# Block 1's slots and both first gathers ahead of most scatters, the low-part wait of the gates moved, and two output weight tiles split and used in the merge stage

### What is the reference?

```python
proj = hn @ w_in[l]
b_g, c_g, u, q, k, v, f_logit, ga, gb = jnp.split(proj, split_at, axis=-1)
y_a = short_gated_conv(b_g, c_g, u, conv_w[l]) @ w_conv_out[l]
...
attn = forgetting_attention(q, k, v, f_logit + b_forget[l], q_norm_g[l], k_norm_g[l])
y_b = attn @ w_att_out[l]
y = (jax.nn.sigmoid(ga) * y_a + jax.nn.sigmoid(gb) * y_b) @ w_merge_out[l]
h = h + y
h = h + hierarchical_moe(rms_norm(h, norm2_g[l]), ...)
```

```python
order = jnp.argsort(eid)
pcounts = (counts + MOE_BLOCK - 1) // MOE_BLOCK * MOE_BLOCK
dest = pstart[s_eid] + jnp.arange(A, dtype=jnp.int32) - start[s_eid]
slot_tok = jnp.full((P,), N, jnp.int32).at[dest].set(tok[order])
...
h = jax.nn.silu(xb @ w_gate[e]) * (xb @ w_up[e])
return h @ w_down[e]
```

### Which lines change?

Four edits: the wait for the convolution's low parts goes below the first product of the gates. Two tiles of `w_merge_out` are split in the merge stage, into places that are free by then, and PE runs their products for the first 256 tokens at the stage's end (the residual stage still splits all eight tiles, and leaves out these products for those tokens). In `experts`, DVE works out `dest` ahead of the table, then block 1's slots, and only then the low parts of x and of the UP weights; PE finds block 1's slots ahead of its first product. POOL gathers block 1's x (all 128 rows) after 6 of the 16 scatters, where it came after 10 before, and without waiting for the table.

```diff
-            pe.wait_ge(conv_lo, KT)
             with pe.Fori(0, KT) as m:
                 pe.wait_ge(evac[0], m + 9)
                 ring.product(pe, 3 * m + 24, 0, hT, out_of[0], tokens)
+                pe.wait_ge(conv_lo, KT)
                 pe.wait_ge(evac[1], m + 9)
@@ merge @@
+EARLY = 2
+class EarlyOutput:
+    def __init__(self, mem, sem):
+        at = ((106496, 110592), (98304, 102400))
+        self.hi = [mem.at(f"rs_ehi{k}", at[k][0], [P, D], F32R) for k in range(EARLY)]
+        self.lo = [mem.at(f"rs_elo{k}", at[k][1], [P, D], F32R) for k in range(EARLY)]
...
+            act.wait_ge(ring.used, KT + 1)
+            act.wait_ge(w_o_quarters[1][0], 16)
+            for k in range(EARLY):
+                act.activation(w_o_early.hi[k][:], w_o_quarters[0][0][:, k, :], ACT.Copy).then_inc(w_o_early.hi_done, 1)
             merged_hi(KT - 1)
...
+            for k in range(EARLY):
+                dve.wait_ge(w_o_early.hi_done, k + 1)
+                dve.tensor_tensor(w_o_early.lo[k][:], w_o_quarters[0][0][:, k, :], f32(w_o_early.hi[k][:]),
+                                  ALU.subtract).then_inc(w_o_early.lo_done, 1)
             merged_lo(KT - 1, 1, KT // 2 - 1)
...
+            pe.wait_ge(w_o_early.lo_done, EARLY)
+            pe.wait_ge(lo_done, KT - 1)
+            for k in range(EARLY):
+                for t in range(2):
+                    rows = slice(t * P, (t + 1) * P)
+                    for c in halves:
+                        split3(pe, py[t][:, c], m_hi[:, k, rows], m_lo[:, k, rows], w_o_early.hi[k][:, c],
+                               w_o_early.lo[k][:, c], k == 0, False)
@@ Router.casts @@
+        self.link(dve, dve.tensor_scalar(self.next_slot[:], self.slot[:], float(P), None, ALU.add))
@@ residual @@
-            product((0, 1))
+            product((0, 1), range(EARLY, KT))
@@ experts, POOL @@
                     pool.wait_ge(dest_done, 1)
-                    scatter_tokens(pool, io, dest, pay, range(5), scattered)
-                    pool.wait_ge(x_clear, 1)
-                    pool.wait_ge(tab_in, 16)
-                if left:
+                    scatter_tokens(pool, io, dest, pay, range(3), scattered)
+                    pool.wait_ge(tokens_done, 2)
+                    pool.indirect_dma_start(
+                        x_sb[1][:], None, io["xn"],
+                        bass.IndirectOffsetOnAxis(ap=slot_in[1][:, 0:1], axis=0)).then_inc(x_in, 16)
+                elif left:
                     load_x(b + 1, 1 - par)
                 if early(b, 1):
-                    scatter_tokens(pool, io, dest, pay, range(5, NB), scattered)
+                    scatter_tokens(pool, io, dest, pay, range(3, NB), scattered)
                     pool.wait_ge(scattered, 16 * 2 * NB)
@@ experts, DVE @@
+            dve.wait_ge(e4_done, 1)
+            link(dve.tensor_reduce(gsum[:], e4[:], AX.X, ALU.add))
+            dve.wait_ge(em_done, 1)
+            link(dve.scalar_tensor_tensor(out=w1[:], in0=em[:], scalar=1.0, in1=gsum[:], op0=ALU.add, op1=ALU.mult))
+            link(dve.reciprocal(weights[:, 0], w1[:]))
+            link(dve.tensor_tensor(weights[:, 1], weights[:, 0], em[:], ALU.mult))
             slot_token(0)
+            link(dve.tensor_tensor(pos[:], pos[:], bst128[:].unsqueeze(2).to_broadcast([P, NE, NB]), ALU.add))
+            for c, oh in enumerate((router.oh1, router.oh2)):
+                link(dve.tensor_tensor(hit[:], oh[:], pos[:].rearrange("p e b -> p b e"), ALU.mult))
+                link(dve.tensor_reduce(destf[:, c, :], hit[:], AX.X, ALU.add))
+            dve.tensor_copy(dest[:], destf[:]).then_inc(dest_done, 1)
...
             dve.tensor_copy(tabi[:], tabf[:]).then_inc(tab_done, 1)
...
-            tiles.split_lo(dve, UP, 0)
...
-            dve.tensor_copy(dest[:], destf[:]).then_inc(dest_done, 1)
-            x_split(0, 0)
-            tiles.split_lo(dve, UP, 1)
-            link(dve.tensor_scalar(router.slot[:], router.slot[:], float(P), None, ALU.add))
             for c in range(2):
                 for t in range(NB):
-                    dve.tensor_scalar(hit_second[:, NB * c + t, :], router.slot[:], destf[:, c, t:t + 1], None,
+                    dve.tensor_scalar(hit_second[:, NB * c + t, :], router.next_slot[:], destf[:, c, t:t + 1], None,
                                       ALU.is_equal).then_inc(hits, 1)
-            dve.memset(x_sb[1][:], 0.0).then_inc(x_clear, 1)
             slot_token(1)
+            x_split(0, 0)
+            tiles.split_lo(dve, UP, 0)
+            tiles.split_lo(dve, UP, 1)
@@ experts, PE @@
                 if early(b, 1):
                     turn_x(0, 0)
+                    pe.wait_ge(hits, 3 * NB)
+                    for n in range(2 * NB):
+                        last = pe.matmul(p_route[:, 2:4], hit_second[:, n, :], router.pair[:, n % NB, :],
+                                         start=(n == 0), stop=(n == 2 * NB - 1))
+                    last.then_inc(counted, 1)
                 pe.wait_ge(xlo_done, b + 1)
...
                 half(GATE, 1, b, par, x, [p_gate[:]])
-                if early(b, 1):
-                    pe.wait_ge(hits, 3 * NB)
-                    for n in range(2 * NB):
-                        last = pe.matmul(p_route[:, 2:4], hit_second[:, n, :], router.pair[:, n % NB, :],
-                                         start=(n == 0), stop=(n == 2 * NB - 1))
-                    last.then_inc(counted, 1)
                 half(UP, 0, b, par, x, [p_up[:]])
```

More of the change, by code:

```diff
@@ L1103, in _, with merge @@
                                 ks=range(KT - 1))
-def merge(nc, mem, sem, ctx, io, aT, mT, ring, first_out, w_o_quarters):
+EARLY = 2
[4 more added lines that the diff above has]
+        self.lo = [mem.at(f"rs_elo{k}", at[k][1], [P, D], F32R) for k in range(EARLY)]
+        self.hi_done, self.lo_done = sem("rs_ehi_done"), sem("rs_elo_done")
+def merge(nc, mem, sem, ctx, io, aT, mT, ring, first_out, w_o_quarters, w_o_early, py):
     m_hi, m_lo = mT
@@ L1238 @@
     W = 2 ** 100
-    CASTS, PICK = 11, 20
+    CASTS, PICK = 12, 20
     PICKED = CASTS + NB // 2 * PICK
@@ L1259, in __init__ @@
         self.before, self.slot, self.pair = tile("before", P), tile("slot", P), tile("pair", NB, 2)
+        self.next_slot = tile("next_slot", P)
         self.pidx, self.pidx128, self.spare_f, self.minus_spare = (
@@ L1345, in pick, with residual @@
         link(dve.tensor_tensor(self.dm[:, tiles], self.m2[:], self.m1[:], ALU.subtract))
-def residual(nc, mem, sem, ctx, io, mT, x2, logits, retired, first_raw, acc_stored, router, first_block):
+def residual(nc, mem, sem, ctx, io, mT, x2, logits, retired, first_raw, acc_stored, router, first_block, py, turn_out):
     m_hi, m_lo = mT
@@ L1370, in residual @@
     ident = io["ident"]
-    py = [ctx.enter_context(nc.psum_tensor(f"rs_y{i}", [P, D], F32)) for i in range(2)]
-    pT = ctx.enter_context(nc.psum_tensor("rs_T", [P, KT, P], F32))
+    pT = turn_out[:, :].rearrange("p (k q) -> p k q", k=KT)
     pl = ctx.enter_context(nc.psum_tensor("rs_l", [P, BANK], F32))
@@ L1648, in experts @@
              "h_done", "h_turned", "h_hi", "h_lo", "y_done", "stored", "y_free", "passed", "pool_passed",
-             "token_in", "x_clear", "acc_out")
+             "token_in", "acc_out")
     (x_in, gate_done, up_done, down_done, x_turned, xhi_done, xlo_done, silu_done,
      h_done, h_turned, hhi_done, hlo_done, y_done, stored, y_free, passed, pool_passed,
-     token_in, x_clear, acc_out) = (
+     token_in, acc_out) = (
         sem("ex_" + n) for n in names)
@@ L1757, in load_x @@
             def load_x(b, par):
[L1759 to L1764, removed]
+                gate(pool, x_turned, b - 1, pool_passed)
+                gate(pool, token_in, 16 * b - 16, pool_passed)
                 move_rows(pool, b, lambda n: pool.indirect_dma_start(
@@ L2133, in program @@
                         [sem(f"rs_raw_in{i}") for i in range(4)])
+        w_o_early = EarlyOutput(mem, sem)
+        py_stages = ExitStack()
+        py = [py_stages.enter_context(nc.psum_tensor(f"rs_y{i}", [P, D], F32)) for i in range(2)]
         with ExitStack() as c:
-            merge(nc, mem, sem, c, io, (a_hi, a_lo), (m_hi, m_lo), merge_units, merge_out, w_o_quarters)
-        both_stages.close()
+            merge(nc, mem, sem, c, io, (a_hi, a_lo), (m_hi, m_lo), merge_units, merge_out, w_o_quarters, w_o_early, py)
         if upto < 5:
@@ L2143, in program @@
         with ExitStack() as c:
-            residual(nc, mem, sem, c, io, (m_hi, m_lo), x2, logits, first, w_o_quarters, acc_stored, router, expert_tiles)
+            residual(nc, mem, sem, c, io, (m_hi, m_lo), x2, logits, first, w_o_quarters, acc_stored, router, expert_tiles, py,
+                     merge_out)
+        py_stages.close()
+        both_stages.close()
         retired.close()
```

### Where does the old version spend its time?

One profiled execution on the slowest core, in us unless ns is written; L12 is line 12 of the kernel. 1 busy time (PEld: TensorE's weight loads), 2 busy tenths in 40 slices (PEclk: granted clock), 3 DMA queues, 4 the chain that ended last, 5 costly groups with the idle time before them and its releaser, 6 DMA issues. The chain is left out here.

```text
span 2109.5 us, 26753 instructions
## 1 busy us (share of the span) xinstructions
PE 1992.9 (94%) x9580; PEld 1612.0 (76%) x9580; DVE 1094.2 (52%) x1264; ACT 879.5 (42%) x1013; POOL 207.3 (10%) x235
## 2 busy tenths in 40 slices
PE   6999999999989999999999999896699999999995
PEld 5999997888868877756666678675588878888874
DVE  5333221111124442146666654456698888889883
ACT  5211112122123332224444442213287777778772
POOL 0000000000000000000000000000422232222221
PEclk9999999999999999989999999997699999999998
DMA  6733435434316656122323224335699999999994
GB/s 136 75 48 42 50 50 57 83 73 86 76 53 160 160 121 152 31 62 62 93 72 83 62 73 166 134 129 199 195 383 384 386 384 380 379 380 382 382 381 145
DMA packets 132000, 356.00 MB, mean 169 GB/s; under 512 B 16737, under 2 KB 75154, under 8 KB 107298
## 3 DMA queue, kind: packets, MB, share of 16 engines
q1 hardware_dynamic: 114530, 301.47, 46.5%
q0 software_dynamic: 17408, 53.70, 9.5%
HBM read 306.04 MB, written 53.29 MB: 170 GB/s over the span
## 5 line engine op out<-in xcount | busy, mean ns | idle before, releaser
L1880 DVE TENSOR_TENSOR ex_wlo<-ex_raw,ex_whi 128x2048 fp32r<-128x2048 f32 x188 | 421.9, 2287 | 68.4 <-ACT ex_whi L1813 68.0
L1813 ACT ACTIVATE ex_whi<-ex_raw 128x2048 fp32r<-128x2048 f32 x186 | 351.1, 1914 | 8.7 <-PE ex_pgate L90 7.3
L332 PE MATMUL cm_o<-h_hi,cm_wlo 128*128 128x342 f32 (+1 forms) x768 | 203.0, 359 | 4.9 <-DVE c_lo L514 4.2
L332 PE MATMUL cm_o<-h_lo,cm_whi 128*128 128x342 f32 (+1 forms) x768 | 201.1, 356 | 0.0
L332 PE MATMUL cm_o<-h_hi,cm_whi 128*128 128x342 f32 (+1 forms) x768 | 200.4, 356 | 0.0
L1076 PE MATMUL at_o<-at_pt,vx 128*128 128x512 f32 (+4 forms) x448 | 180.5, 484 | 0.0
L907 ACT ACTIVATE at_pt<-at_st 128x512 f32<-128x512 f32 (+4 forms) x224 | 101.1, 451 | 189.7 <-PE at_st L1062 148.8
L794 PE MATMUL qk_mm<-qk_wlo,h_hi 128*128 128x512 f32 (+1 forms) x416 | 167.3, 402 | 9.0 <-DVE qk_wlo L677 9.0
L322 DVE TENSOR_TENSOR cm_wlo<-cm_raw,cm_whi 128x1024 fp32r<-128x1024 f32 x48 | 58.6, 1222 | 215.5 <-ACT cm_whi L318 214.4
L795 PE MATMUL qk_mm<-qk_whi,h_lo 128*128 128x512 f32 (+1 forms) x416 | 165.3, 397 | 0.0
L796 PE MATMUL qk_mm<-qk_whi,h_hi 128*128 128x512 f32 (+1 forms) x416 | 164.1, 394 | 0.0
(11 more groups left out here) (304 smaller groups left out, 3653.1 us busy)
## 6 DMA issues: line engine op xcount, KB each, us to landing
ex_raw<-in_w_exp_gate_dram SPq DMA_DIRECT2D x64, 1024.0 KB, 14.1
ex_raw<-in_w_exp_up_dram SPq DMA_DIRECT2D x64, 1024.0 KB, 13.9
ex_raw<-in_w_exp_down_dram SPq DMA_DIRECT2D x64, 1024.0 KB, 14.3
cm_raw<-in_w_in_dram SPq DMA_DIRECT2D x40, 512.0 KB, 8.1
qk_raw<-in_w_in_dram SPq DMA_DIRECT2D x12, 1024.0 KB, 8.5
at_ka<-ka_scratch SPq DMA_DIRECT2D x32, 260.0 KB
qa_scratch<-qk_t POOLq DMA_DIRECT2D x8, 1024.0 KB, 13.3
at_qa<-qa_scratch SPq DMA_DIRECT2D x16, 512.0 KB
```

Source lines behind the costliest of these rows:

```text
L332: last = pe.matmul(out, w[s][:, k, :], y[:, k, c], start=(k == 0 and step == 0), stop=(k == KT - 1 and step == 2))
L1813: act.activation(w_hi[2 * unit + s][:], raw[par][2 * unit + s][:], ACT.Copy).then_inc(whi, 1)
L1880: dve.tensor_tensor(w_lo[par][2 * unit + s][:], raw[par][2 * unit + s][:], f32(high[:]), ALU.subtract).then_inc(wlo, 1)
```

### How long did it take before?

| | before |
|---|---|
| median of 3 runs | 2116.27 us (2114.43 to 2117.39) |
| the profiled execution | 2111.2 us, span 2109.5 us |
| PE matmul busy | 1992.9 us, 94% |
| DVE busy | 1094.2 us, 52% |
| ACT busy | 879.5 us, 42% |
| POOL busy | 207.3 us, 10% |
| DMA | 356.00 MB, mean 169 GB/s |

### What did the forecast say?

PE, busy 94% of the span and never waiting for expert weights after 1520 us, was taken as the bound, so its filled idle time counts: 4.2 + 2.3 + 7 = 13.5 us, giving 2103 us, range 2097 to 2109.

### Faster or slower?

New time over old: 0.9977, so close to no change.

| | before | changed |
|---|---|---|
| median | 2117.06 us (19 runs, 2112.09 to 2121.04) | 2112.05 us (19 runs, 2108.55 to 2116.11) |
| ratio | | 0.9977, 95% interval 0.9970 to 0.9984 |
| the profiled execution | 2111.2 us, span 2109.5 us | 2114.85 us, span 2113.0 us |

The ratio of 0.9977 is a gain of 4.9 us (3.4 to 6.4). The two profiled executions lie at opposite ends of their spreads: the one of before took less than any of the 19 runs, 5.9 us less than their median, and the changed one 2.8 us more than its median. So places in the two spans aren't subtracted to get the gain; durations inside a stage are compared, and the trace of before shows one of the fastest executions, not a typical one.

A forecast was written before the change was run, and what follows sets the result against it.

The forecast's parts named there:

- The waits for x of the later blocks: Experts, later blocks: PE's gather waits, 5.2 us in all, may move either way; the slower-side case tripled them (+10.4 us).
- Gates: Gates: PE's 4.2 us wait for the last c_lo is hidden, as the next product does not read it: -4.2 us.
- Merge stage: Merge: 24 early matmuls fill 5.5 us of PE's 7.5 us hole; about 1.8 us paid at the lower clock: -2.3 us.
- The experts: Experts' start: the 8.5 us wait for block 1's x vanishes, block 2's scatter chain moves 5.9 us earlier: about -7 us.
- block 1's gather right behind the sixth scatter: Experts' start, POOL: gather 1 goes behind six scatters, near 1496 us, and PE's wait for it vanishes.
- the rival, a weight stream without room: Weight stream, DMA share 1.02: without room, the expert part gives only 1 to 2 us, time near 2108; chance one in six.
- PE 13 us ahead: Experts' start: with block 1's wait gone, PE alone would be 13 us ahead, but must wait for block 2's slots.

### Why the forecast missed: two parts held, and the experts' opening went the other way

**The outcome in one sum.** The change gained 5.0 us by the medians. Its edits to the gates and the merge stage, with the old opening of the experts, gained 8.85 us; the new opening alone, in the kernel before, lost 3.1 us. The forecast of 13.5 us had put 4.2, 2.3 and 7 us to the three parts. The main cause of the small gain is the experts' opening: it took PE's wait of 8.5 us for block 1's x away and set one of 15.8 us for block 2's x in its place. With the gates' and merge edits and the old opening, the stretch from the product of ranks, with which the experts begin, to block 2's x took 63.6 us, and with the new opening 67.8 us: 4.2 us, for 4.4 us in the time by the ratios. The waits for x of the later blocks, which the forecast left open either way, did not move (5.3 us for 5.2).

**Gates: the mechanism was right, the size too small.** The step moved PE's wait for the convolution's low parts behind a product that does not read them, and counted only the idle time, 4.2 us. TensorE's clock had fallen with it: in the 4 us in which the hole ended the granted clock was 0.57 (of its two levels the lower, 1.2 GHz, for most of that time) and 9 matmuls ran where 19 run now. Idle time and clock together are 6.0 us, and the moved wait alone took 7.7 us off the kernel (4.7 to 9.9). The Trainium skill's page "TensorE: Matmul & The Clock Gate" (What's actually happening) says that an idle array falls back to 1.2 GHz and activity brings 2.4 GHz back; this trace agrees.

**Merge stage: right.** The step ran 24 products of two tiles in the hole ahead of the residual stage and priced the clock behind it too: forecast 2.3 us, 2.1 us by the traces; no run holds this edit alone. The hole shrank from 7.5 to 4.9 us, not to nothing, since the remaining tiles' low parts come no earlier; the matmuls behind it still began at the lower clock.

**The experts: the step that failed** took the chain from the first scatter to block 2's gather as a fixed 31.9 us that moves 5.9 us forward with the token positions, and forecast a gain of 7 us; the 1.1 us between them was slack without a figure of its own. The positions did come 6 us earlier in the stage. The chain then took 48.1 us, 16.1 more than in the trace of before and 13.6 more than in that of the old opening behind the same two early edits, for three reasons.

- *A hole on POOL, 6.2 us.* The forecast put block 1's gather right behind the sixth scatter, and there was a wait of 6.5 us for that block's slots. The 32 small matmuls that find them took 6.99 us. Before, they ran behind the first GATE product, at a granted clock of 1.00, in 3.63 us; now they run behind a wait, at 0.50. Block 0's 16 such matmuls had taken 3.6 us in the kernel before, at the lower clock, and that price was there to be read. With ten scatters ahead of block 1's gather instead of six, the hole was 1.4 us and the kernel 2.8 us faster (3.2 by the ratios).
- *A collision in the DMA engines, 6.6 us.* A PE that no longer waits for block 1 frees weight buffers early, and the loads of the next experts start at once. The last scatters landed 3.2 us later, and reading the slots took 3.4 us more, at a DMA share of 1.00 where it had been 0.01. With those loads held until block 2's x had landed, POOL stood 1.4 us for the landing and 2.9 us for the slots, and the kernel took 2104.4 us, 7.6 us less than the full change took (5.7 by the ratios). The slots' read is the new opening's own: it took 3.4 us with the old opening behind the same early edits. The landing is not: there it took 5.4 us too, without the new opening, so holding the loads won back more than the new opening had lost. The Trainium skill's page "DMA: Bandwidth & Descriptors" (Queues, rings and completion order) says that a DMA engine takes turns between its queues by packets. By that rule a 1 KB read would wait for packets of the loads; the runs show the wait, not the turns.
- *Long scatters, 3.3 us.* Six of the 16 scatters took 1.9 to 2.6 us instead of 0.97 us, for two before. They stayed so with the weight loads held, the last of them at a DMA share of 0.03, and each began while DVE subtracted a 128x2048 weight tile.

What was named as the rival, a weight stream without room, had the right place and the wrong mechanism: in the experts' opening PE never stood for weights. The stream's harm is that it shares the DMA engines with the small transfers on which the next block hangs. Nor was PE 13 us ahead, as forecast: it came to block 2's x 52.0 us after the ranks, against 59.3 us before, so some 7 us ahead, because the slow slot matmuls now stand in front of its first product, which starts 28.4 us after the ranks for 20.4.

**What stays open.** Holding the loads and putting ten scatters ahead together gave 2102.4 us and left a wait of 4.4 us. There the scatters landed 6.8 us behind the last one, among loads asked for ahead of the hold; a hold that begins earlier wasn't tried. With the gates' and merge edits and the old opening PE also waited 2.9 us for block 2's x, where the trace before shows none, and with the gates' edit alone 3.4 us. The landing took 5.4 and 3.4 us in these, for 2.5; why it stays long for some microseconds after the loads have ended isn't shown, nor whether the rest is the lead or the spread of single executions. Single executions differ early on too: with nothing changed ahead of the experts, the residual stage's first product came at 1342.3 us in one trace and 1340.7 us in another.

### What carries over to other kernels?

When a wait is taken away, ask what the freed engine will trigger, and whether the next link of the same chain can pay for it: here the weight loads of a faster TensorE slowed the small transfers that its next block needed, and holding 1 MB loads back, by 20 us, made the kernel 7.6 us faster by the medians (5.7 by the ratios). Follow the chain to the block behind the one whose wait is removed, and price each link under the new neighbours, not under the old ones. Count a hole on TensorE with the lower clock behind it, and don't put small matmuls that others wait for into a stretch where the clock is down.

### What did the runs show of the hardware that had not been expected?

The issue of an indirect scatter on POOL depends on what DVE does. The timeline of DVE in the changed kernel, beside the two long scatters at 1492.38 us (2.63 us) and 1495.32 us (1.88 us), and further on beside a short one of POOL:

```profile
1491.87 4.48 DVE L1251 TENSOR_TENSOR ex_wlo<-ex_raw,ex_whi 128x2048 fp32r<-128x2048 f32 x2
...
1503.17 2.29 DVE L1907 TENSOR_TENSOR ex_wlo<-ex_raw,ex_whi 128x2048 fp32r<-128x2048 f32 x1 [1.42 <-ACT ex_whi L1840]
```

```profile
1502.89 0.97 POOL L1624 DMA_INDIRECT tokens_scratch<-pay,dest  x1 [0.30 <-issue]
```

The first row is two subtractions of 2.29 us each; the first long scatter ends 0.9 us behind the first, the second 0.9 us behind the second (1497.20 for 1496.35), and the next one, with DVE idle, took 0.97 us. All six long scatters end 0.8 to 0.9 us behind a subtraction. So a scatter that begins while such an instruction runs stands until it has ended and then takes nearly its usual time; the one at 1502.89 us, already under way when the subtraction of 1503.17 us began, took 0.97 us. The Trainium skill's page "SBUF — State Buffer" (Who interferes with whom) says that DVE and GpSimd share a pair of ports under an exclusive lock, and that a DVE instruction with two SBUF inputs contends with GpSimd's reads; this trace agrees.

The 32 matmuls of 2 columns took 3.63 us at a granted clock of 1.00 and 6.99 us at 0.50: even matmuls this small, with PEld busy on their 128x128 weights for 6.90 of those 6.99 us, take nearly twice as long at the lower clock.
